# Rotary partner of the two-softmax layers made on VectorE by four 32-partition products instead of by a permutation matmul on TensorE

### What is the reference?

```python
def apply_rope(x, cos, sin):
    ...
    x1, x2 = jnp.split(x.astype(f32), 2, axis=-1)
    return jnp.concatenate([x1 * cos - x2 * sin, x2 * cos + x1 * sin], axis=-1).astype(x.dtype)

def da_latent(h, ctx_k, ctx_v, cos, sin, p, lam_init):
    b = h.shape[0]
    q, k, v = da_project(h, p)
    q = apply_rope(q, cos, sin)
    k = apply_rope(k, cos, sin)
    ...
```

### Which lines change?

In layers 0 and 3 the permutation matmul is left out. VectorE multiplies each block of 32 partitions of the normed tile by the sine of the same partitions and writes the product to the neighbouring block of `turn`; as the sign of the sine is now that of the other partner, the last step subtracts. The windowed layer keeps its permutation.

```diff
-            def pe_partner(pe, e):
-                wait(pe, "head_norm", e + 1)
-                share(pe, "partner_taken", e + 1)
-                done(nc.tensor.matmul(bank(SHARED, LAT), K["swap32"], dst(e)[:, CTX:TOK], start=True, stop=True), "partner")
-
...
             def dve_rope(dve, link, e):
                 x = dst(e)[:, CTX:TOK]
-                wait(dve, "partner", e + 1)
-                done(nc.vector.tensor_tensor(turn[:, e % 2], bank(SHARED, LAT), K["sin"], ALU.mult), "partner_taken")
+                wait(dve, "head_norm", e + 1)
+                for b in range(4):
+                    src, to = slice(32 * b, 32 * b + 32), slice(32 * (b ^ 1), 32 * (b ^ 1) + 32)
+                    ins = nc.vector.tensor_tensor(turn[to, e % 2], x[src], K["sin"][src], ALU.mult)
+                link(ins)
                 link(nc.vector.tensor_tensor(x, x, K["cos"], ALU.mult))
-                done(nc.vector.tensor_tensor(x, x, turn[:, e % 2], ALU.add), "roped")
+                done(nc.vector.tensor_tensor(x, x, turn[:, e % 2], ALU.subtract), "roped")
...
-                        if part in (1, 2) and h < KT:
-                            pe_partner(pe, 2 * h + part - 1)
```

More of the change, by code:

```diff
@@ L1306, in da @@
             add(kout_ready=3, kv_stored=32, acc_taken=RUNS, keys_turned=4, exp_done=2 * N, roped=TILES, o_ready=N)
-            add(**{w: TILES for w in ("head_sq", "head_sum", "head_log", "head_std", "head_norm", "partner", "partner_taken")})
+            add(**{w: TILES for w in ("head_sq", "head_sum", "head_log", "head_std", "head_norm")})
             add(acc_taken=KT)
```

### Where does the old version spend its time?

How to read it: one execution, slowest core, us unless ns; L and a number is a source line. 1 busy time by engine, 2 the same in 40 slices (tenths; PEclk the granted TensorE clock), 3 DMA queues, 4 the chain that set the end, 5 groups by cost and what they waited for, 6 DMA issues and landing times. The chain is left out here.

```text
span 2628.2 us, 51658 instructions
## 1 busy us (share of the span) xinstructions
PE 2452.4 (93%) x21880; PEld 1975.7 (75%) x21880; DVE 1103.6 (42%) x2039; ACT 908.2 (35%) x1687; POOL 281.6 (11%) x275
## 2 busy tenths in 40 slices
PE   4999899998998999998999999989999999889999
PEld 2566579997576777776699975459999755569998
DVE  2333243433504657653344434634333334434444
ACT  1344243232223445341333324533333244433332
POOL 0000011000003333330011100001111000001111
PEclk7999999999999999999999999999999999999999
DMA  8533266665122221312333321136665222134341
GB/s 273 178 120 114 95 204 196 192 192 154 51 96 74 85 61 57 104 41 84 107 124 123 127 85 65 37 96 193 210 212 185 81 74 71 56 104 128 128 128 57
DMA packets 310247, 312.77 MB, mean 119 GB/s; under 512 B 14306, under 2 KB 308012, under 8 KB 309932
## 3 DMA queue, kind: packets, MB, share of 16 engines
q1 hardware_dynamic: 302784, 304.09, 36.2%
q10 hardware_dynamic: 7276, 5.95, 0.7%
HBM read 305.55 MB, written 4.46 MB: 118 GB/s over the span
## 5 line engine op out<-in xcount | busy, mean ns | idle before, releaser
L635 PE MATMUL psum<-parts 128*128 128x384 f32 x5376 | 952.7, 336 | 0.0
L635 PEld LDWEIGHTS psum<-parts 128*128 128x128 f32 x5376 | 930.3, 188 | 22.7 <-DVE xT L439 7.4
L762 DVE TENSOR_TENSOR parts<-slab,parts 128x2048 fp32r<-128x2048 f32 x128 | 293.5, 2293 | 180.7 <-ACT parts L702 180.5
L702 ACT ACTIVATE parts<-slab 128x2048 fp32r<-128x2048 f32 x128 | 244.7, 1912 | 353.8 <-PE psum L635 353.8
L754 POOL TENSOR_TENSOR parts<-room_mlp,parts 128x384 fp32r<-128x384 f32 x128 | 130.0, 1016 | 1870.6 <-DVE room_mlp L772 1870.6
L439 DVE SCALAR_TENSOR_TENSOR xT<-psum,mod,xT 128x128 f32<-128x128 f32 x320 | 118.0, 412 | 390.0 <-PE psum L635 262.3
L974 PE MATMUL psum<-hT,slab 128*128 128x384 f32 x512 | 185.4, 506 | 10.3 <-DVE hT L421 8.8
L772 DVE TENSOR_TENSOR room_mlp<-hT 128x384 f32<-128x384 f32 x128 | 74.4, 581 | 234.4 <-ACT hT L707 234.4
L707 ACT ACTIVATE hT<-psum 128x384 f32<-128x384 f32 x128 | 63.0, 492 | 315.3 <-PE psum L635 230.9
L974 PEld LDWEIGHTS psum<-hT,slab 128*128 128x128 f32 x512 | 94.3, 194 | 81.6 <-issue 23.7
L640 PE MATMUL psum<-parts 128*128 128x384 f32 x512 | 108.2, 370 | 25.8 <-DVE parts L762 23.5
(11 more groups left out here) (285 smaller groups left out, 3260.9 us busy)
## 6 DMA issues: line engine op xcount, KB each, us to landing
slab<-in_mlp_w SPq DMA_DIRECT2D x128, 1024.0 KB, 5.3
ada_slab<-in_ada_w SPq DMA_DIRECT2D x72, 1024.0 KB, 7.4
slab<-in_da_wqkv SPq DMA_DIRECT2D x24, 1024.0 KB, 5.4
slab<-in_ada_w SPq DMA_DIRECT2D x24, 1024.0 KB, 7.4
slab<-in_rwkv_wrkv SPq DMA_DIRECT2D x12, 1024.0 KB, 5.0
slab<-in_da_wo SPq DMA_DIRECT2D x8, 1024.0 KB, 5.0
slab<-in_swa_wqkv SPq DMA_DIRECT2D x6, 1024.0 KB, 5.0
slab<-in_rwkv_wo SPq DMA_DIRECT2D x4, 1024.0 KB, 8.0
```

The lines of the kernel that those rows point to most:

```text
L635: mm = nc.tensor.matmul(out, x(a), y(b), start=first and n == 0, stop=last and n == 2)
L702: nc.scalar.activation(w[:, r % 2, 0], slab[:, g % SLOTS], ACT.Copy).then_inc(sem("hi_ready"), 1)
L762: nc.vector.tensor_tensor(w[:, r % 2, 1], slab[:, (start + r) % SLOTS], w[:, r % 2, 0].bitcast(F32), ALU.subtract).then_inc(split_ready, 1)
```

### How long did it take before?

| | value |
|---|---|
| time, median of 3 | 2629.3 us (2626.79 to 2630.73) |
| profiled execution | 2630.23 us, span 2628.2 us |
| TensorE (PE) busy | 2452.4 us, 93% |
| VectorE (DVE) / ScalarE (ACT) busy | 42% / 35% |
| layer 0, 70 to 110 us | PE 39.44, DVE 11.51, ACT 12.75 of 40 us |
| layer 0, 190 to 230 us | PE 38.62, DVE 15.30, ACT 16.78 of 40 us |
| layer 3, 2160 to 2200 us | PE 36.59, DVE 16.38, ACT 17.63 of 40 us |

### What did the forecast say?

The prediction took both layers as bound by TensorE (busy 96 to 99% in layer 0's stretches, about 92% in layer 3's). A gain of 14.1 - 3.5 - 2 = 8.6 us gave 2620.7 us, 8 in 10 between 2613 and 2629.

### What happened to the run time?

Change in run time: +0.46%.

The changed kernel takes 2641.88 us (median of 6, 2637.05 to 2643.69) where the kernel before takes 2629.36 us on the same chip: ratio 1.0046, interval 1.0035 to 1.0056, about 12.5 us slower. The prediction was 2620.7 us.

What follows compares the result with a forecast made beforehand.

Steps and rivals of the forecast that it cites:

- strongest way to slower: Two-softmax layers: rotary delays combine and transposes, 1.0 us in half of 32 tiles, 16 us, about 2637; slower by over 0.2%: 0.10.
- about 8.6 us should reach the end: Layers 0 and 3: net gain after waits for ScalarE, 14.1 - 3.5 - 2 = 8.6 us.
- 14.1 us for the 32 permutations: TensorE, layers 0 and 3: each permutation removed saves 0.44 us, 32 at most 14.1 us.
- 5.5 us lost to waits for ScalarE's evictions: TensorE waits for evictions of keys (3.5 us, layer 3) and values (2 us counted) take back part of the saving.
- The part in layer 3: Values projection, layer 3: 7 late entries seen; removing the key slot's permutation only lengthens the wait, 8 x 0.44 = 3.5 us lost.
- layer 0's modulation products cover the same wait: Layer 0: modulation products behind the key slot cover the wait for the keys' eviction, so no loss counted there.
- 3.1 at most: Values product behind the values' eviction: 3 waits in layer 0, 4 in layer 3, 7 x 0.44 = 3.1 us at most.
- The longer rotary, which the prediction held to be hidden: Rotary ends about 0.5 us later in key slot, 1 us earlier in values slot; both expected to stay hidden.
- three more products at 1.0 us: VectorE rotary, each tile: three added products, independent neighbours starting 0.34 us apart, about 1.0 us more work.
- idle time of VectorE ahead of the rotary: VectorE's wait for the permutation before each rotary, 0.55 or 2.07 us, disappears.

### Why was the prediction wrong?

**The main cause: the change made an unchanged layer slower.** Of the 12.5 us lost, 10.2 lie in the RWKV layer, which stands between the two changed ones (454.5 to 464.7 us between the same two products) and whose code is the same. The change takes 80 instructions out of TensorE's list in layer 0. All TensorE code behind them then stands 80 places earlier against the blocks of 256 instructions in which it is fetched. At 12 of the layer's 88 block ends TensorE stood still for over 0.5 us where before it did at 6; which lines these are, and how much they cost, depends on the place. Stalls that no semaphore ends doubled from 8.7 to 17.7 us, 9.0 of the 10.2 us. Another 1.1 us is TensorE's busy time in the layer (412.0 to 413.1 us for the same products); its granted clock stood at 0.50 for 3.4 us right behind a stall of 2.16 us, where the kernel before had 1.00.

That the place is the cause is shown both ways. With 80 idle TensorE instructions added in the setup the changed kernel took 2631.32 us and that layer 456.1 us. With 176 added (80 back, in blocks of 256) the kernel before took 2643.76 us and the layer 468.5 us, its rotary untouched. A part of the stalls comes from 1 MB weight loads issued three at a time: with these sent one by one, the changed kernel took 2633.63 us and 10.7 of the 17.7 us of stalls were gone.

**The step that failed first: the sum held only the two layers where the code changes.** The prediction added what TensorE saves and what VectorE gains there, and took all else as fixed. It did not ask what removing instructions does to the code that follows. Its strongest way to slower was that the longer rotary would hold up combine, the VectorE step that joins the two softmaxes. At 2637 us that came within 5 us of the measured time, but by luck: it priced at 16 us a mechanism that cost 4.7 us of waits.

**The second step that failed: "about 8.6 us should reach the end."** The prediction took 14.1 us for the 32 permutations, less 5.5 us lost to waits for ScalarE's evictions. TensorE did save the 14.1 us (its busy time in the two layers falls by 13.8). But none of it reached the end. TensorE's waits in these layers grew from 25.0 to 40.0 us.

- Values projection behind the eviction of the keys: 7.0 to 13.8 us. The part in layer 3 was right, 7 waits with 0.44 us more each (7.0 to 10.1). That layer 0's modulation products cover the same wait was not: 6 waits, 2.6 us in all, opened where there had been none.
- Values product behind the eviction of the values: 11.0 to 14.5 us, 8 waits with 0.44 more each, 3.5 us; the prediction had 3.1 at most and counted 2 with the waits that would open.
- The longer rotary, which the prediction held to be hidden: transposes behind combine waited 11.7 us instead of 7.0. With one VectorE product in place of four (and the 80 idle instructions in both) these waits were 6.6 us, and the kernel took 2626.56 us, against 2631.32 with four.

**Mis-sized: VectorE's products.** The prediction put three more products at 1.0 us, 0.34 us apart. They stand 0.43 us apart ((1.71 - 0.42) / 3), and from the first product to the end the rotary grew from 1.21 us (2201.14 to 2202.35) to 2.63 us (2201.86 to 2204.49), by 1.4. A product of 32 partitions lasts 411 to 421 ns, one of 128 in the same kernel 424 to 427: a quarter of the partitions saved some 10 ns.

**Right:** the idle time of VectorE ahead of the rotary went away (27.6 us in 32 waits for the permutation before, none after), and in layer 3 the waits that stood right behind a permutation lengthened by its 0.44 us.

What stays open: the waits in the two layers balance to 0.9 us, as the waits grew by 15.0 us and the permutations gave 14.1, but their times grew by 2.3 us (1.7 and 0.6), so 1.4 us is unassigned. With the change in layer 3 alone the kernel took 2631.94 us, 3.8 us over the kernel before beside it; the one trace of it, with a higher clock in that layer, doesn't show where. With the weight loads sent one by one, 5.0 us of stalls stayed on one line (5.4 us without), with no cause found. Why an instruction packet waits for the loads, and is not merely slow beside them, is not shown; packets last about 1 us each in both kernels, and the pauses lie between them.

### What carries over to other kernels?

When an engine's instruction count changes, compare the time of each stage, the unchanged ones too, before explaining anything by the code that changed; waits that no semaphore ends, in the middle of a run of like instructions and a multiple of 256 records apart, were block ends of the instruction stream here. To judge such a change by itself, pad the list with idle instructions in a stretch where the engine waits anyway, so that later code stays in place. Work taken off the busiest engine was worth nothing here, as the next thing it does waits for a chain on other engines: count those waits, and those just below zero, before adding up savings.

### What did the runs show of the hardware?

- TensorE's instructions came in packets of 16.4 KB, one per 256.0 records. In steps of 2,803 records and some 51 us, products stalled for 0.5 to 2.4 us at 12 of 88 block ends, 16.7 us in one layer of 465 us. The Trainium skill, page "Runtime: NRT & Kernel Launch", section "Instruction fetch mechanics", calls this cost mostly hidden; here, between two places of the same code, it moved the whole kernel by 0.4%.
- Where three loads of 1 MB were issued at once, no instruction packet started for 8.5 to 9.8 us in six of the steps (7.4 to 8.8 us in the kernel before). One load at a time, these were at most 7.1 us, and the stalls on three lines fell from 10.7 us to none.
- Moving code by 80 instructions cost 10.2 us in one layer; all 32 permutation products take 14.1 us of TensorE.
- A VectorE product of two operands took 411 to 421 ns on 32 partitions and 424 to 427 ns on 128, at 256 numbers per partition.
